# Another order of ScalarE's roundings and VectorE's sums in the plain blocks of two SwiGLU networks

### What is the reference?

```python
def swiglu(x, wg, wu, wd):
    return (jax.nn.silu(x @ wg) * (x @ wu)) @ wd

h = x + 0.5 * swiglu(rmsnorm(x, g_ffn1), w1g, w1u, w1d)     # 576 tokens, 1024 wide, D_FF 2816
...                                                          # attention of two head groups
h = h + 0.5 * swiglu(rmsnorm(h, g_ffn2), w2g, w2u, w2d)
```

### Which lines change?

In the plain blocks ACT does the next block's part-1 weights and `hidden_hi` right after `silu`, and `comb_hi` last. In the fourth block (f = 4), ACT does the first pair's `hi_sums` and `hi_a1` ahead of `silu`, and DVE does `combine_lo`, `weight_sums`, `lo_sums` and `lo_a1` ahead of `hidden_lo(3)` and `gate_out(4)`. On PE the norm sums of the second network come one k later.

```diff
@@ gate_up_block (PE)
-                    if f == 0 and part == 1 - ffn and k == KD - 2:
+                    if f == 0 and part == 1 - ffn and k == KD - 2 + ffn:
                         norm_sums(2 * ffn, NORM_BANK)
@@ plain_gate_up (ACT)
+                if f + 1 == PLAIN:
+                    hi_sums(ffn_no, PLAIN, 0)
+                    hi_a1(ffn_no, PLAIN)
                 silu(ffn_no, f)
+                if f + 1 < PLAIN:
+                    if ffn_no or f:
+                        hi_block(("gu", ffn_no, f + 1, 1))
+                    hidden_hi(ffn_no, f)
                 if ffn_no and f == 0:
 
                     act.wait_ge(k_stored[B_HEADS - 1], 16)
                     act.wait_ge(bs_stored, 16)
                 if f < KH:
                     comb_hi(ffn_no, f)
-                if f + 1 < PLAIN:
-                    if ffn_no or f:
-                        hi_block(("gu", ffn_no, f + 1, 1))
-                    hidden_hi(ffn_no, f)
-                else:
-                    hi_sums(ffn_no, PLAIN, 0)
-                    hi_a1(ffn_no, PLAIN)
@@ plain_gate_up (DVE)
-                else:
+                elif f + 1 < PLAIN:
                     hidden_lo(ffn_no, f - 1)
...
                 else:
                     combine_lo(ffn_no, f - 1)
-                    gate_out(ffn_no, f)
                     weight_sums(ffn_no, PLAIN)
                     lo_sums(ffn_no, PLAIN, 0)
                     lo_a1(ffn_no, PLAIN)
+                    hidden_lo(ffn_no, f - 1)
+                    gate_out(ffn_no, f)
```

### What did one profiled run look like?

One profiled execution on the slowest core, in us unless ns is written; L12 is line 12 of the kernel. 1 busy time (PEld: TensorE's weight loads), 2 busy tenths in 40 slices (PEclk: granted clock), 3 DMA queues, 4 the chain that ended last, 5 costly groups with the idle time before them and its releaser, 6 DMA issues.

```text
span 1162.7 us, 18955 instructions
## 1 busy us (share of the span) xinstructions
PE 1093.1 (94%) x7874; PEld 1057.8 (91%) x7874; DVE 702.2 (60%) x1046; ACT 477.0 (41%) x803; POOL 88.7 (8%) x84
## 2 busy tenths in 40 slices
PE   9989999999999999778898859999999999999995
PEld 9989999999999999766777639999999999999994
DVE  5887832588863333556677744478883248886324
ACT  6445531256553333223344443334563125555221
POOL 0000000000001111312222102200000000000012
PEclk9999999999999999888999869999999999999997
DMA  5233123222222241300021102223313222222202
GB/s 191 74 109 109 54 97 103 93 81 102 98 76 76 94 140 60 123 19 27 21 73 37 50 1 73 79 84 111 110 50 101 91 105 76 107 96 76 77 26 82
DMA packets 22660, 94.43 MB, mean 81 GB/s; under 512 B 2928, under 2 KB 6000, under 8 KB 18096
## 3 DMA queue, kind: packets, MB, share of 16 engines
q1 hardware_dynamic: 22576, 93.23, 24.0%
HBM read 88.24 MB, written 4.98 MB: 80 GB/s over the span
## 4 chain that ended last, share of the span: by engine, by line
PE 75%; DVE 14%; ACT 6%; issue 4%; POOL 0%; DVEq 0%; ACTq 0%; POOLq 0%
PE acc L594 34%; PE acc L663 33%; PE acc L756 3%; ACT w_hi L950 2%; DVE w_lo L1291 1%; PE acc L733 1%; ACT c_hi L1028 1%; DVE comb L1405 1%; PE acc L851 1%; DVE st L1605 1%; DVE st L1598 1%; ACT probs L1174 1%; ACT probs L1184 1%; DVE probs L1639 1%; DVE res L1740 1%
## 5 line engine op out<-in xcount | busy, mean ns | idle before, releaser
L1291 DVE TENSOR_TENSOR w_lo<-raw,w_hi 128x1024 fp32r<-128x1024 f32 (+3 forms) x145 | 175.5, 1211 | 266.8 <-ACT w_hi L950 266.0
L663 PE MATMUL acc<-c_hi,w_hi 128*128 128x288 f32 x952 | 282.5, 297 | 5.5 <-DVE w_lo L1291 5.5
L663 PE MATMUL acc<-c_lo,w_hi 128*128 128x288 f32 x952 | 283.3, 298 | 0.0
L663 PE MATMUL acc<-c_hi,w_lo 128*128 128x288 f32 x952 | 283.3, 298 | 0.0
L950 ACT ACTIVATE w_hi<-raw 128x1024 fp32r<-128x1024 f32 (+3 forms) x145 | 149.1, 1028 | 190.6 <-PE acc L594 175.3
L594 PE MATMUL acc<-h_hi,w_hi 128*128 128x288 f32 x1024 | 222.7, 297 | 3.9 <-DVE w_lo L1291 3.9
L594 PE MATMUL acc<-h_lo,w_hi 128*128 128x288 f32 x1024 | 221.6, 296 | 0.0
L594 PE MATMUL acc<-h_hi,w_lo 128*128 128x288 f32 x1024 | 221.5, 296 | 0.0
L663 PEld LDWEIGHTS acc<-c_hi,w_hi 128*128 128x128 f32 x952 | 179.9, 189 | 6.0 <-DVE w_lo L1291 6.0
L663 PEld LDWEIGHTS acc<-c_lo,w_hi 128*128 128x128 f32 x952 | 179.8, 189 | 0.0
L663 PEld LDWEIGHTS acc<-c_hi,w_lo 128*128 128x128 f32 x952 | 179.5, 189 | 0.0
(11 more groups left out here) (198 smaller groups left out, 1327.6 us busy)
## 6 DMA issues: line engine op xcount, KB each, us to landing
raw<-in_w1gu SPq DMA_DIRECT2D x17, 1024.0 KB, 4.8
raw<-in_w2gu SPq DMA_DIRECT2D x17, 1024.0 KB, 4.8
raw<-in_w1d SPq DMA_DIRECT2D x16, 704.0 KB, 4.1
raw<-in_w2d SPq DMA_DIRECT2D x16, 704.0 KB, 4.1
raw<-in_w_qk SPq DMA_DIRECT2D x13, 512.0 KB, 3.6
raw<-in_w1gu SPq DMA_DIRECT2D x10, 512.0 KB, 4.6
raw<-in_w2gu SPq DMA_DIRECT2D x10, 512.0 KB, 3.7
raw<-in_w_out SPq DMA_DIRECT2D x8, 512.0 KB, 3.5
```

The lines of the kernel that those rows point to most:

```text
L663: m = nc.tensor.matmul(acc[:, banks[side(f)], 0:HALF], w_part[:, col:col + P], x_part[:, k, c, :], start=n in (P1, P5, P2) and k == 0 and ...
L1291: return nc.vector.tensor_tensor(cols, src, hi.bitcast(FP32), ALU.subtract).then_inc(split_ready, 1)
```

### How fast was the old version?

| | |
|---|---|
| median of 3 runs | 1163.64 us (1162.18 to 1164.63) |
| the profiled execution, its own time | 1164.48 us |
| its span | 1162.7 us |
| PE, DVE, ACT, POOL busy | 94%, 60%, 41%, 8% of the span |
| plain blocks of the first network, on DVE | 26.8 to 84.3 us |
| plain blocks of the second network, on DVE | 752.8 to 814 us |
| matmul starts in the plain blocks | two every 0.267 us, 12.8 us for 96 |
| first pair product starts, first network | 84.40 us |
| granted clock, 86 to 89 us | 0.56 (0.87 in the 3 us before, 1.00 after) |

### What was expected?

PE was taken to bound the plain blocks, only just. First network +5.3 us and second +2.4 us made 7.7 us; with 1 us for the clock the forecast was 1172.3 us, between 1168 and 1176 us.

### Faster or slower?

Run time went up by 0.89%.

The changed kernel took 1174.62 us (median of 5 runs, 1171.23 to 1175.43) against 1163.61 us before (5 runs): ratio 1.0089, 95% interval 1.0077 to 1.0101. It is 11.0 us slower. The profiled execution took 1174.62 us, its span is 1172.8 us; before they were 1164.48 and 1162.7 us, so the two traces have 10.1 us between them. The other 0.87 us is the profiled execution of before, which was that much above the median of its five runs (1164.48 against 1163.61); the changed kernel's was its median. Blocks are counted from 0 here: block 4 (f = 4) is the fifth and last plain block, and the pair products begin with block 5.

What follows compares the result with a forecast made beforehand.

Steps and rivals of the forecast that it cites:

- The loop that feeds PE: Plain blocks: c_hi behind h_hi lengthens the loop through DVE and ACT from 12.38 to about 14.2 us, against PE's 12.8.
- DVE is late: First network's plain blocks: DVE falls behind by 1.5, 3.3 and 5.1 us in the following blocks.
- First network: combine_lo(3) starts 6 us later, earlier pair sums give back 0.67 us; pair products start at about 89.7, not 84.4: +5.3 us.
- Second network: Up to the pairs: the lengthened loop costs +3.2 us, later norm sums hide about 0.8 us, together +2.4 us.
- The 1.8 us wait of PE: Second network's plain blocks: the first part-1 w_hi comes earlier, which removes this 1.8 us wait.
- One more fall of the clock: Entries of the pairs: waits of over 4 us may lower the granted clock once more, put at 1 us.
- The other side: Plain blocks: PE's lead absorbs the later c_hi, only savings stay, 1158.3 us; faster by over 0.2% had chance 0.05.
- The savings counted in that sum: Within the 1158.3 us case: 1.8 + 0.8 us of waits, and 1.35 us of hidden_lo and gate_out twice.

### Why was the prediction right in its mechanism and short in one term?

The main cause, shown: ACT rounds the combined inputs (`c_hi`, 1.9 us) in each of the first four plain blocks of a network. The change put that behind the rounding of the hidden values (`h_hi`), so it no longer runs while ACT would be idle but between DVE's last product of a block and the next part-0 weights. DVE's period per block rose from 12.38 to 14.07 us, past the 12.8 us that PE needs for a block, and PE waits. With ACT's new order alone the kernel of before took 1177.01 us against 1162.47. With `c_hi` put back ahead of `h_hi` in the changed kernel, and nothing else, it took 1155.39 us. Each against its own runs of the kernel before, that is 7.1 us less where the changed kernel took 11.0 us more. The Trainium skill, page "Trainium Architecture — The Big Picture", section "Inside one NeuronCore", states that each engine has an instruction stream of its own and meets the others only through semaphores. The trace agrees: in the changed kernel's block 2 ACT idled 5.38 us, 4.7 of them with the input of `c_hi` finished, because `h_hi` stood ahead of `c_hi` in its stream.

- *The loop that feeds PE (DVE's product, `h_hi`, the next weights' `w_hi`, their `w_lo`) grows from 12.38 to about 14.2 us, past PE's 12.8.* Measured 14.07 us; 12.21 us with `c_hi` back in its place. Right; the earlier part-1 weights gave 0.2 us (12.38 - 12.21) and not 0.1.
- *DVE is late by 1.5, 3.3 and 5.1 us in the next blocks.* Measured 1.40, 3.09 and 4.78 us.
- *First network: the last `combine_lo` starts 6 us later, the pair sums no longer behind `gate_out` give back 0.67 us, so the pair products (block 5 on) start at 89.7 instead of 84.4 us.* Measured 89.65, but with both parts smaller: `combine_lo` starts 5.71 us later (81.78 for 76.07) and 0.46 us comes back. The two errors, 0.3 and 0.2 us, offset each other, which is luck of a small size.
- *Second network: +3.2 us from the loop, -0.8 us from the norm sums moved one k later, +2.4 us.* The shift there is 2.42 us; the stretch from DVE's reciprocal, which opens the plain blocks, to the first pair product grew from 59.73 to 62.93 us, 3.2 us, and the norm sums wait 0.6 for 1.4 us.
- *The 1.8 us wait of PE in the second network's plain blocks goes.* It went: with `c_hi` ahead of `h_hi`, no wait of the gate and up blocks is left there. In the changed kernel three waits of the longer loop, 2.5 us together, stand in its place.
- *One more fall of the clock, 1 us.* This term was mis-sized. In the profiled executions the changed kernel falls back by a further 1.06 us behind the first network's entry of the pairs, where the clock was already down before but for a shorter time, and by 1.37 us behind the second's, where it was not: 2.4 us. After both 4.43 us waits the granted clock is at 0.50, which is the lower of TensorE's two levels, 1.2 against 2.4 GHz. The prediction counted one fall and missed that the known one would get longer. The Trainium skill, page "TensorE: Matmul & The Clock Gate", section "Part 1: The HAM clock gate", states these same two levels. The traces agree: in half-microsecond windows around both entries the granted clock is 0.50 or 1.00, and between them only in the window in which it changes.
- *The other side, 1158.3 us, if PE's lead absorbed the later `c_hi` and only the savings stayed.* It did not. With three of four roundings late the kernel still took 1167.06 us against 1155.39 with none late. The savings counted in that sum are real, though, and were put too low: 5.3 us in the sum, 7.1 us with every `c_hi` ahead of `h_hi` (1155.39 against 1162.47); the fall of the clock at the first network's pairs, which then did not come, is part of that.

The terms 5.3, 2.4 and 1 us made 8.7 us; the traces give 5.25, 2.42 and 2.4, together 10.1. The medians are 11.0 us apart. The last 0.87 us is that the profiled execution of the kernel before was above the median of its five runs (1164.48 against 1163.61); what made that execution longer stays open. Runs of the changed kernel spread over 4 us, and the fastest (1171.23 us) is the one with the highest mean granted clock (0.966 against 0.961 to 0.965).

### What carries over to other kernels?

Write down the loop that feeds the bottleneck, engine by engine, and compare its period with the bottleneck's own: here 12.38 against 12.8 us, so 0.4 us of room for 1.9 us of rounding. On an in-order engine, work that can run during an idle wait must stand ahead of the instruction that waits; "do the urgent thing first" backfires when the urgent thing's input comes last, since all that stands behind it then falls into the loop. A change may hold a gain and a loss: without that single move, the rest of this one made the kernel 0.65% faster than before.

### What did the runs show of the hardware?

Waits of equal length did not always end in the same clock. A 2.1 us wait of PE before part 1 of block 2 left the granted clock at 1.00 in the kernel before, and was followed by 0.61 and 0.54 in two windows of 2 us with ACT's old order and the rest of the change; 1.73 us waits at the pairs were followed by 0.50 in the first network and 1.00 in the second, in one execution (only the last `c_hi` put ahead). The two 4.43 us waits of the changed kernel and the two 4.9 us waits with ACT's new order alone were all followed by 0.50. Waits of 1.94 us (`c_hi` ahead of `h_hi`) and 1.95 us (the changed kernel) before part 1 of block 2 were followed by 1.00 and by 0.50. So a price for the clock behind a wait of about 2 us is a chance, not a term.

And a fall of the clock can be free. In the changed kernel it came also after the 1.95 us wait at 50 us:

```profile
50.00:52.00 2.00, 1.59 (x8) 1.59 (x9) 1.03 (x2) 0.94 (x3) 0.00 (x0) 0.74 0.26 53
52.00:54.00 2.00, 2.00 (x11) 2.00 (x10) 0.00 (x0) 2.00 (x3) 0.00 (x0) 0.50 0.61 215
54.00:56.00 2.00, 2.00 (x15) 2.00 (x15) 1.41 (x2) 0.56 (x1) 0.00 (x0) 0.90 0.03 6
```

PE lost about 1.7 us there ((1 - 0.74) x 2 + (1 - 0.50) x 2 + (1 - 0.90) x 2), yet from the reciprocal to the first pair product the first network took 62.88 us, and the second, with no fall in its plain blocks, 62.93 us. DVE and ACT set the pace: PE's later start after a wait is fixed by `w_lo`, so the lost time came out of waits that PE would have had.

Executions also differ where no edit reached. Between the same two DVE instructions around the attention (at 468.15 and 705.35 us in the kernel before) the traces took 237.2 us (before), 237.2 (changed), 235.4 (ACT's old order kept), 237.3 (`c_hi` ahead), 237.3 (new order alone) and 235.4 (last `c_hi` ahead). The granted clock falls several times in that stage in every trace, and not in the same places; that this is the cause is not shown. So a comparison of two spans carries some 2 us of chance, and the stretches between marks are the better measure.
